# A SwiGLU feed-forward whose gate and up products are formed as 2 by 2 blocks in Strassen's form

## The chip, the core and the metric

The kernel runs on one NeuronCore of a Trainium2 chip. The metric is the device time of one execution in microseconds (us), the median of several runs. The engines are TensorE (PE in the rows, PEld for its weight loads), VectorE (DVE), ScalarE (ACT), GpSimd (POOL) and SyncE (SP), which issues most transfers. SBUF is the memory on the core; PSUM is the memory that TensorE accumulates in, eight banks `ps0` to `ps7`, of 128 rows by 512 f32 each.

## The reference

One decoder layer over 256 tokens with 2048 channels, f32 throughout:

```
a = rmsnorm(h, g_mix) ; z = a @ w_in            # 2048 x 5120
h = h + concat(attention(z), conv(z)) @ w_out
f = rmsnorm(h, g_ffn)
h = h + (silu(f @ w_gate) * (f @ w_up)) @ w_down   # d_ff = 5632
gte = sigmoid(rmsnorm(h, g_ple) @ w_pgate + b_pgate)
h = h + (p @ w_ple) * gte
out = rmsnorm(h, g_final)
```

The change lies in the fourth line. `w_gate` and `w_up` are 2048 by 5632, `w_down` is 5632 by 2048.

## The kernel before

**Splits.** Every f32 operand of a large product is split into two parts that TensorE multiplies as fp32r: `hi`, a rounded copy made by ScalarE (`split_hi`, L490), and `lo`, the f32 value less `hi`, made by VectorE (`split_lo`, L735) or, for some units ahead of the feed-forward, by GpSimd (L437). A product is then three matmuls, `hi*hi`, `hi*lo` and `lo*hi` (L1097 to L1099).

**Units.** Weights move in units called `m`: two blocks of 128 rows of one panel of 512 columns, 128 x 1024 elements in SBUF. Two units arrive in one transfer of 1 MB into one of four buffers `w_raw`; each unit is then split into one of four slots of `w_hi` and `w_lo`. The split of unit `m + 4` waits until TensorE is done with unit `m` (`slot_free`, on the semaphore `half_done`). A raw buffer is loaded anew when its second unit is split. In `tokens_by_columns` a unit costs TensorE 12 matmuls of 512 columns: two row blocks, two token tiles of 128, three products.

**The feed-forward.** The 5632 columns are 11 panels of 512. Panel 0's gate and up run ahead of the loop (units `FFN0` to `LOOP0 - 1`, 16 units). Each of the `LOOPS` = 10 iterations has `PER_LOOP` = 24 units: 8 of the next panel's gate, 8 of its up, and 8 of the present panel's `w_down` (four column panels, two units each). Silu of the gate (`swish_of`, L652), the product with up (`swiglu`, L959), turning the result by TensorE (`turn_act`, L1140) and splitting it lie between them; `add_panel` (L776) adds a down panel from PSUM to `h`. The norm's factor `rstd` is applied to the results of gate and up, so that the operand `nT` is x times the gain only. The last `w_down`, `w_ple` and `w_pgate` follow the loop.

**Order.** Each engine's program is written out by hand: at unit `m` an engine does its own work of that place, then its split for unit `m + 4`. Engines meet by semaphores alone. `by_pool` names the units whose `lo` is GpSimd's; in the feed-forward there are none.

## Time and profile before

| | |
|---|---|
| median of 3 runs | 1189.22 us (1189.06 to 1189.47) |
| time of the profiled execution | 1189.45 us |
| its span, first to last instruction | 1187.6 us |
| mean granted TensorE clock | 0.997 of 2.4 GHz |

The profile is one execution. Its span is 1.85 us shorter than its own time; the rest lies around the instructions. An engine's busy time counts its instructions from start to end, and consecutive instructions may overlap a little at their ends. The idle time in front of an instruction stands in brackets with what ended it.

### The profile page before, as it was taken

Reading aid. Unit: us, or ns where it says so; the run is one execution under the profiler, and the core shown is the slowest. Engines: PE = TensorE matmul, PEld = TensorE weight load, DVE = VectorE, ACT = ScalarE, POOL = GpSimd, SP = SyncE. Lnnn points to the kernel's source line nnn. Section 1 sums busy time; section 2 is a strip of 40 time slices with the busy share of each in tenths; the row PEclk is TensorE's granted clock in tenths of the full one; section 3 lists DMA queues with packets and bytes.
Section 4 is the critical chain, followed back from the end, with each engine's and each line's share of the span. In section 5 each row is a group of like instructions: output and inputs, shape, how many; then the busy total and the mean of one; then the engine's idle time right before and its main releaser. Section 6 shows DMA issues by size and latency. Waiting matters only on the chain.

```text
span 1187.6 us, 16327 instructions
## 1 busy us (share of the span) xinstructions
PE 1176.5 (99%) x6102; PEld 1010.6 (85%) x6102; DVE 728.4 (61%) x971; ACT 552.0 (46%) x692; POOL 110.8 (9%) x66
## 2 busy tenths in 40 slices
...
GB/s 343 204 178 177 178 178 179 163 157 163 193 180 265 192 181 197 188 194 195 179 194 192 179 209 177 194 194 178 209 178 191 198 179 191 196 178 177 186 169 71
DMA packets 111705, 223.30 MB, mean 188 GB/s; under 512 B 3785, under 2 KB 5009, under 8 KB 111408
## 3 DMA queue, kind: packets, MB, share of 16 engines
...
q10 hardware_dynamic: 464, 0.66, 0.2%
...
## 4 chain that ended last, share of the span: by engine, by line
PE 95%; issue 1%; DVE 1%; ACT 1%; POOL 1%; POOLq 0%; DVEq 0%; ACTq 0%
PE ps L1099 25%; PE ps L1097 25%; PE ps L1098 25%; PE ps L1131 5%; PE ps L1130 5%; PE ps L1132 5%; PE ps L1140 1%; PE ps L1106 0%; PE ps L1280 0%; ACT nT_hi L522 0%; ACT w_hi L490 0%; PE ps L1348 0%; PE ps L1350 0%; PE ps L1385 0%; PE ps L1349 0%
## 5 line engine op out<-in xcount | busy, mean ns | idle before, releaser
L735 DVE TENSOR_TENSOR w_lo<-w_raw,w_hi 128x1024 fp32r<-128x1024 f32 x370 | 458.7, 1241 | 431.0 <-ACT w_hi L490 430.4
L490 ACT ACTIVATE w_hi<-w_raw 128x1024 fp32r<-128x1024 f32 x406 | 430.2, 1060 | 590.9 <-PE ps L1099 494.0
L1097 PE MATMUL ps<-w_hi,nT_hi 128*128 128x512 f32 x864 | 339.2, 393 | 0.0
L1099 PE MATMUL ps<-w_hi,nT_lo 128*128 128x512 f32 x864 | 336.6, 390 | 0.0
L1098 PE MATMUL ps<-w_lo,nT_hi 128*128 128x512 f32 x864 | 336.4, 389 | 0.0
L1099 PEld LDWEIGHTS ps<-w_hi,nT_lo 128*128 128x128 f32 x864 | 162.2, 188 | 33.9
L1098 PEld LDWEIGHTS ps<-w_lo,nT_hi 128*128 128x128 f32 x864 | 162.3, 188 | 33.2
L1097 PEld LDWEIGHTS ps<-w_hi,nT_hi 128*128 128x128 f32 x864 | 162.3, 188 | 33.1
L1097 PE MATMUL ps<-w_hi,oT_hi 128*128 128x512 f32 x480 | 188.1, 392 | 0.0
L1099 PE MATMUL ps<-w_hi,oT_lo 128*128 128x512 f32 x480 | 187.0, 390 | 0.0
L1098 PE MATMUL ps<-w_lo,oT_hi 128*128 128x512 f32 x480 | 186.9, 389 | 0.0
L1130 PE MATMUL ps<-nT_hi,w_hi 128*128 128x256 f32 x496 | 141.3, 285 | 0.0
L1131 PE MATMUL ps<-nT_lo,w_hi 128*128 128x256 f32 x496 | 140.4, 283 | 0.0
L1132 PE MATMUL ps<-nT_hi,w_lo 128*128 128x256 f32 x496 | 140.4, 283 | 0.0
L1099 PEld LDWEIGHTS ps<-w_hi,oT_lo 128*128 128x128 f32 x480 | 90.1, 188 | 18.8
L1098 PEld LDWEIGHTS ps<-w_lo,oT_hi 128*128 128x128 f32 x480 | 90.2, 188 | 18.4
L1097 PEld LDWEIGHTS ps<-w_hi,oT_hi 128*128 128x128 f32 x480 | 90.2, 188 | 18.3
L437 POOL TENSOR_TENSOR w_lo<-w_raw,w_hi 128x1024 fp32r<-128x1024 f32 x36 | 86.5, 2403 | 185.4 <-ACT w_hi L490 185.4
L791 DVE SCALAR_TENSOR_TENSOR ps<-arena,taps,ps 128x256 f32<-128x256 f32 x232 | 94.8, 482 | 1.2 <-ACT ps L598 1.2
L1131 PEld LDWEIGHTS ps<-nT_lo,w_hi 128*128 128x128 f32 x496 | 95.2, 192 | 0.0
L1130 PEld LDWEIGHTS ps<-nT_hi,w_hi 128*128 128x128 f32 x496 | 95.2, 192 | 0.0
L1132 PEld LDWEIGHTS ps<-nT_hi,w_lo 128*128 128x128 f32 x496 | 95.2, 192 | 0.0
(162 smaller groups left out, 573.8 us busy)
## 6 DMA issues: line engine op xcount, KB each, us to landing
...
```

The costliest lines, as they stand in the source:

```text
L437: nc.gpsimd.tensor_tensor(w_lo[:, m % SLOTS], w_raw[:, (m // 2) % RAW, rows], w_hi[:, m % SLOTS].bitcast(F32), ALU.subtract).then_inc(lo_r ...
L490: nc.scalar.activation(slot_of(m)[0], w_raw[:, (m // 2) % RAW, rows], ACT.Copy).then_inc(hi_ready, 1)
L735: nc.vector.tensor_tensor(lo, w_raw[:, (m // 2) % RAW, rows], hi.bitcast(F32), ALU.subtract).then_inc(lo_ready, 1)
L791: ins = nc.vector.scalar_tensor_tensor(dst, u[:, c, tap:tap + T], taps[:, c, tap:tap + 1], conv_sum(c), ALU.mult, ALU.add)
L1097: nc.tensor.matmul(banks[t][:, :], x_hi[:, k, rows], w_hi[:, s, k], start=start, stop=False)
L1098: nc.tensor.matmul(banks[t][:, :], x_hi[:, k, rows], w_lo[:, s, k], start=False, stop=False)
L1099: ins = nc.tensor.matmul(banks[t][:, :], x_lo[:, k, rows], w_hi[:, s, k], start=False, stop=stop)
L1130: nc.tensor.matmul(dst, w_hi[:, s, k, cols], x_hi[:, k], start=start, stop=False, skip_group_check=True)
L1131: nc.tensor.matmul(dst, w_hi[:, s, k, cols], x_lo[:, k], start=False, stop=False, skip_group_check=True)
L1132: ins = nc.tensor.matmul(dst, w_lo[:, s, k, cols], x_hi[:, k], start=False, stop=stop, skip_group_check=True)
L1140: ins = nc.tensor.transpose(banks[k // 2][:, at:at + P], src[:, t, c * NP + k * P:c * NP + (k + 1) * P], ident[:, :])
```

## The change

A quad is four weight blocks: rows `2i` and `2i + 1` of gate and of up, for the same 512 columns. With x's two row blocks and two token tiles this is a 2 by 2 block product. It was eight block products; in Strassen's form (Winograd's variant) it is seven, P1 to P7, each for 128 tokens only. For this

- GpSimd forms four sums of weights a quad (`weight_sums`: one instruction over two blocks, two over one block each), two quads ahead;
- ScalarE and VectorE split seven blocks a quad and not eight: units of 2, 1, 2 and 2 blocks. Each split block now serves three matmuls of 512 columns, where it served six;
- x is multiplied by its norm's factor first. `join_x` on GpSimd adds `nT_hi` and `nT_lo`, `normalise` on VectorE multiplies, `x_sums` on GpSimd forms four sums a quad, and all is split (`a_hi`, `a_lo`, `s_hi`, `s_lo`), once, in units `FFN0 + 7` to `LOOP0 - 1`;
- after the eighth quad ScalarE and VectorE combine the seven products (L1213) and VectorE multiplies by silu (L1268);
- the down units keep their products. Their `lo` is GpSimd's for four units of eight (`POOL_DOWN`), VectorE's for the others. Their banks are `DOWN_BANKS`;
- the rows for the end (`b_rows`, `gf_rows`) are loaded after the loop. An iteration has 40 units of unequal size: 32 of quads and 8 of down.

```diff
+POOL_DOWN = (4 * QUADS + 2, 4 * QUADS + 3, 4 * QUADS + 6, 4 * QUADS + 7)
+TURN_HALF_AT = (1, 3)
+RB1_AT = FFN0 + 6
+NORMAL_AT = [RB1_AT + 1 + i // 2 for i in range(QUADS)]
+A_AT = [max(RB1_AT + 2 + i, FFN0 + 2 * i + 3) for i in range(QUADS - 1)] + [LOOP0 - 1]
+S_AT = [RB1_AT + 3 + i for i in range(QUADS - 1)] + [LOOP0 - 1]
...
 def by_pool(m):
+    if LOOP0 <= m < PLE0:
+        return (m - LOOP0) % PER_LOOP in POOL_DOWN
     return 8 <= m < POOL_UNTIL and (m % 4 == 3 or m % 2 == 1 and m >= POOL_HALF)
 def lo_count(m, it=0):
-    return sum(by_pool(i) == by_pool(m) for i in range(m + 1)) + PER_LOOP * it
+    each = len(POOL_DOWN) if by_pool(m) else PER_LOOP - len(POOL_DOWN)
+    return sum(by_pool(i) == by_pool(m) for i in range(m + 1)) + each * it
+def quad_unit(e, i, u):
+    return LOOP0 + PER_LOOP * e + 4 * i + u
...
+        P1, P2, P3, P4, P5, P6, P7, SPARE = ps[2], ps[3], ps[4], ps[6], ps[5], ps[1], ps[0], ps[7]
+        DOWN_BANKS = [(SPARE, P1), (P2, P6), (SPARE, P1), (P6, P4)]
...
+        def source_of(m):
+            if LOOP0 <= m < PLE0:
+                j = (m - LOOP0) % PER_LOOP
+                if j < 4 * QUADS:
+                    i, unit = j // 4, j % 4
+                    raw = w_raw[:, i % RAW]
+                    return (raw[:, 0:4:3], raw[:, 2:3], w_sums(i)[:, 0:2], w_sums(i)[:, 2:4])[unit]
+                return w_raw[:, (j - 4 * QUADS) // 2 % RAW, 2 * (m % 2):2 * (m % 2) + 2]
+            return w_raw[:, (m // 2) % RAW, 2 * (m % 2):2 * (m % 2) + 2]
+        def in_slot(m, ap):
+            one = LOOP0 <= m < PLE0 and (m - LOOP0) % PER_LOOP < 4 * QUADS and m % 4 == 1
+            return ap[:, 0:1] if one else ap
...
+            def load_quad(i, cols):
+                raw = w_raw[:, i % RAW]
+                sp.dma_start(raw[:, 0:4:3], w_gate_v[:, 2 * i:2 * i + 2, cols]).then_inc(quad_ready[i % RAW], 16)
+                sp.dma_start(raw[:, 1:3], w_up_v[:, 2 * i:2 * i + 2, cols]).then_inc(quad_ready[i % RAW], 16)
+            def quad_split(i, it):
+                sp.wait_ge(lo_ready, lo_count(quad_unit(0, i, 3), it))
+            def load_down(c, rows):
+                sp.dma_start(w_raw[:, c], w_down_v[:, rows, c * NP:(c + 1) * NP]).then_inc(raw_ready[c], 16)
+            for i in range(QUADS):
+                slot_split(n)
+                load_quad(i, slice(0, NP))
+                n += 1
+            for i in range(RAW):
+                slot_split(n)
+                load_quad(i, slice(NP, 2 * NP))
+                n += 1
+            def feed_forward(it, last):
+                for i in range(RAW, QUADS):
+                    quad_split(i - RAW, it)
+                    load_quad(i, bass.ds(it * NP + NP, NP))
                 for c in range(4):
-                    load(n + 8 + c, w_down_v[:, bass.ds(it * 4, 4), c * NP:(c + 1) * NP], it)
+                    quad_split(c + RAW, it)
+                    load_down(c, bass.ds(it * 4, 4))
+                if not last:
+                    for i in range(RAW):
+                        slot_split((LOOP0 + 4 * QUADS) // 2 + RAW + i, it)
+                        load_quad(i, bass.ds(it * NP + 2 * NP, NP))
+            with sp.Fori(0, LOOPS - 1) as it:
+                feed_forward(it, False)
+            feed_forward(LOOPS - 1, True)
...
+            def join_x(i):
+                pool.wait_ge(nT_ready, 4 + i // 2 + 1)
+                nc.gpsimd.tensor_tensor(x_norm(i), nT_hi[:, 2 * i:2 * i + 2].bitcast(F32), nT_lo[:, 2 * i:2 * i + 2].bitcast(F32),
+                                        ALU.add).then_inc(x_joined, 1)
+            def x_sums(i):
+                pool.wait_ge(x_normal, i + 1)
+                if i >= 2:
+                    pool.wait_ge(s_ready, i - 1)
+                x, out_s = x_norm(i), s_raw(i)
+                a11, a12, a21, a22 = x[:, 0, 0:P], x[:, 1, 0:P], x[:, 0, P:T], x[:, 1, P:T]
+                nc.gpsimd.tensor_tensor(out_s[:, 0], a21, a22, ALU.add).then_inc(s_step, 1)
+                nc.gpsimd.tensor_tensor(out_s[:, 2], a11, a21, ALU.subtract).then_inc(s_step, 1)
+                pool.wait_ge(s_step, 4 * i + 1)
+                nc.gpsimd.tensor_tensor(out_s[:, 1], out_s[:, 0], a11, ALU.subtract).then_inc(s_step, 1)
+                pool.wait_ge(s_step, 4 * i + 3)
+                nc.gpsimd.tensor_tensor(out_s[:, 3], a12, out_s[:, 1], ALU.subtract).then_inc(s_step, 1)
+            def weight_sums(e, i, it=0):
+                q = QUADS * e + i
+                pool.wait_ge(quad_ready[i % RAW], 32 * (2 + 2 * e + i // 4 + 1) + 64 * it)
+                raw, sums_of = w_raw[:, i % RAW], w_sums(i)
+                before_it = quad_unit(e, i, 0) - (8 if i >= 2 else 16)
+                if e == 0 and i < 2:
+                    pool.wait_ge(a_ready, (4, 6)[i])
+                    pool.wait_ge(s_ready, (4, 6)[i])
+                else:
+                    pool.wait_ge(lo_ready, lo_count(before_it + 2, it))
+                nc.gpsimd.tensor_tensor(sums_of[:, 0:2], raw[:, 1:3], raw[:, 0:2], ALU.subtract).then_inc(w_sum_ready, 1)
+                if not (e == 0 and i < 2):
+                    pool.wait_ge(lo_ready, lo_count(before_it + 3, it))
+                pool.wait_ge(w_sum_ready, 3 * q + 1 + 3 * QUADS * it)
+                nc.gpsimd.tensor_tensor(sums_of[:, 2], raw[:, 2], sums_of[:, 0], ALU.subtract).then_inc(w_sum_ready, 1)
+                pool.wait_ge(w_sum_ready, 3 * q + 2 + 3 * QUADS * it)
+                nc.gpsimd.tensor_tensor(sums_of[:, 3], raw[:, 3], sums_of[:, 2], ALU.subtract).then_inc(w_sum_ready, 1)
...
+            for i in range(6):
+                join_x(i)
             root(1, 2)
+            for i in range(6, QUADS):
+                join_x(i)
+            for i in range(QUADS):
+                x_sums(i)
+            for i in range(2):
+                weight_sums(0, i)
+            def feed_forward(it, last):
+                for i in range(2, QUADS):
+                    weight_sums(0, i, it)
+                split_lo(LOOP0 + POOL_DOWN[0], it)
+                split_lo(LOOP0 + POOL_DOWN[1], it)
+                if not last:
+                    weight_sums(1, 0, it)
+                split_lo(LOOP0 + POOL_DOWN[2], it)
+                split_lo(LOOP0 + POOL_DOWN[3], it)
+                if not last:
+                    weight_sums(1, 1, it)
...
+            def normalise(i):
+                ve.wait_ge(x_joined, i + 1)
+                ve.wait_ge(down_read, 7)
+                nc.vector.tensor_tensor(x_norm(i), x_norm(i), along_tokens(2), ALU.mult).then_inc(x_normal, 1)
+            def a_lo(i):
+                ve.wait_ge(a_hi_ready, i + 1)
+                hi, lo = a_parts(i)
+                nc.vector.tensor_tensor(lo, x_norm(i), hi.bitcast(F32), ALU.subtract).then_inc(a_ready, 1)
+            def s_lo(i):
+                ve.wait_ge(s_hi_ready, i + 1)
+                hi, lo = s_parts(i)
+                nc.vector.tensor_tensor(lo, s_raw(i), hi.bitcast(F32), ALU.subtract).then_inc(s_ready, 1)
...
+            def add_down(c, it):
+                ve.wait_ge(half_done, LOOP0 + 4 * QUADS + 2 * (c + 1) + PER_LOOP * it)
+                ve.wait_ge(down_read, 2 * (c + 1) + 8 * it)
+                for t in range(TT):
+                    cols = slice(c * NP, (c + 1) * NP)
+                    nc.vector.tensor_tensor(h[:, t, cols], DOWN_BANKS[c][t][:, :], h[:, t, cols], ALU.add).then_inc(down_read, 1)
...
+                    if t == 4 * QUADS - 2:
+                        ve.wait_ge(product_copied, 1 + 2 * it)
+                        combine(swish[:, 0], p1_sum, P2[:, :])
+                    if t == 4 * QUADS:
+                        ve.wait_ge(half_done, LOOP0 + t + PER_LOOP * it)
+                        combine(u2_sum, p1_sum, P6[:, :])
+                        ve.wait_ge(product_copied, 2 + 2 * it)
+                        ve.wait_ge(combined, 2 + 7 * it)
+                        combine(u3_sum, u2_sum, P7[:, :])
+                        combine(p1_sum, p5_sum, P3[:, :])
+                        ve.wait_ge(combined, 3 + 7 * it)
+                        combine(swish[:, 1], u3_sum, P4[:, :])
+                    if t == 4 * QUADS + 1:
+                        ve.wait_ge(actT_turned, 2 + 2 * it)
+                        ve.wait_ge(combined, 4 + 7 * it)
+                        combine(act[:, 0], u2_sum, p1_sum)
+                        combine(act[:, 1], u3_sum, p5_sum)
+                    if t == 4 * QUADS + 3:
+                        ve.wait_ge(combined, 7 + 7 * it)
+                        ve.wait_ge(swish_ready, 4 + 2 * it)
+                        for tile in range(TT):
+                            ins = nc.vector.tensor_tensor(act[:, tile], act[:, tile], swish[:, tile], ALU.mult)
+                        ins.then_inc(act_ready, 1)
+                    if t in (4 * QUADS + 2, 4 * QUADS + 4, 4 * QUADS + 6):
+                        add_down((t - 4 * QUADS) // 2 - 1, it)
+                    if last and t >= PER_LOOP - AHEAD:
+                        split_lo(PLE0 + t - (PER_LOOP - AHEAD))
+                    elif not by_pool(LOOP0 + t + AHEAD):
+                        split_lo(LOOP0 + t + AHEAD, it)
+                add_down(3, it)
...
+            def quad(i, it):
+                a_hi, a_lo = a_parts(i)
+                s_hi, s_lo = s_parts(i)
+                a11, a12, a22 = ((a_hi[:, k, tok], a_lo[:, k, tok]) for k, tok in ((0, slice(0, P)), (1, slice(0, P)), (1, slice(P, T))))
+                s1, s2, s3, s4 = ((s_hi[:, k], s_lo[:, k]) for k in range(4))
+                def product(bank, x, unit, f):
+                    s = unit
+                    nc.tensor.matmul(bank[:, :], x[0], w_hi[:, s, f], start=i == 0, stop=False)
+                    nc.tensor.matmul(bank[:, :], x[0], w_lo[:, s, f], start=False, stop=False)
+                    return nc.tensor.matmul(bank[:, :], x[1], w_hi[:, s, f], start=False, stop=i == QUADS - 1)
+                pe.wait_ge(a_ready, i + 1)
+                pe.wait_ge(s_ready, i + 1)
+                arrived(quad_unit(0, i, 0), it)
+                if i == 0:
+                    pe.wait_ge(down_read, 6 + 8 * it)
+                product(P1, a11, 0, 0)
+                product(P2, a12, 0, 1).then_inc(half_done, 1)
+                arrived(quad_unit(0, i, 1), it)
+                product(P3, s4, 1, 0).then_inc(half_done, 1)
+                arrived(quad_unit(0, i, 2), it)
+                product(P5, s1, 2, 0)
+                if i == 0:
+                    pe.wait_ge(swish_ready, 1 + 2 * it)
+                product(P7, s3, 2, 1).then_inc(half_done, 1)
+                arrived(quad_unit(0, i, 3), it)
+                if i == 0:
+                    pe.wait_ge(swish_ready, 2 + 2 * it)
+                    pe.wait_ge(down_read, 7 + 8 * it)
+                product(P6, s2, 3, 0)
+                if i == 0:
+                    pe.wait_ge(down_read, 8 + 8 * it)
+                product(P4, a22, 3, 1).then_inc(half_done, 1)
...
+            def feed_forward(it):
+                for i in range(QUADS):
+                    for half in range(2):
+                        if i == TURN_HALF_AT[half]:
+                            turn_act(half, it)
+                    quad(i, it)
                 for c in range(4):
-                    pe.wait_ge(panel_read, Q_DOWN + c - 1 + 4 * it)
+                    if c == 0:
+                        pe.wait_ge(actT_ready, 2 + 2 * it)
+                        pe.wait_ge(product_copied, 1 + 2 * it)
+                    if c == 1:
+                        pe.wait_ge(combined, 2 + 7 * it)
+                    if c == 2:
+                        pe.wait_ge(down_read, 10 + 8 * it)
+                    if c == 3:
+                        pe.wait_ge(combined, 5 + 7 * it)
+                        pe.wait_ge(down_read, 12 + 8 * it)
                     for k in range(2):
                         rows = slice(2 * k, 2 * k + 2)
-                        tokens_by_columns(LOOP0 + 16 + 2 * c + k, pair_of(Q_DOWN + c), oT_hi[:, rows], oT_lo[:, rows], k == 0, k == 1, it)
+                        tokens_by_columns(LOOP0 + 4 * QUADS + 2 * c + k, DOWN_BANKS[c], oT_hi[:, rows], oT_lo[:, rows], k == 0, k == 1, it)
```

**VectorE in an iteration.** Of the kernel before, the last units of the panel's up, `swiglu`, and the first down units (L731 rows set a register for a wait):

```order
L731 REGISTER_ALU
L735 TENSOR_TENSOR w_lo<-w_raw,w_hi 128x1024
L957 REGISTER_ALU
L959 SCALAR_TENSOR_TENSOR arena<-ps,rstd,arena 128x512 x2
L731 REGISTER_ALU
L735 TENSOR_TENSOR w_lo<-w_raw,w_hi 128x1024
...
L983 ISA
L776 TENSOR_TENSOR h<-ps,h 128x512 x2
```

And of the changed kernel, two quads in the middle of the iteration (`arena` holds the weight sums; units 0 and 1 of a quad come from `w_raw`, units 2 and 3 from the sums):

```order
L954 TENSOR_TENSOR w_lo<-w_raw,w_hi 128x1024
L951 REGISTER_ALU
L954 TENSOR_TENSOR w_lo<-w_raw,w_hi 128x512
L951 REGISTER_ALU
L954 TENSOR_TENSOR w_lo<-arena,w_hi 128x1024
L951 REGISTER_ALU
L954 TENSOR_TENSOR w_lo<-arena,w_hi 128x1024
L951 REGISTER_ALU
L954 TENSOR_TENSOR w_lo<-w_raw,w_hi 128x1024
L1182 REGISTER_ALU
L1184 TENSOR_TENSOR oT_lo<-ps,oT_hi 128x512
```

A panel of gate and up had 16 splits of 1024 elements on VectorE; it now has 24 of 1024 and 8 of 512.

**GpSimd from the last split ahead of the feed-forward on.** Of the kernel before:

```order
L437 TENSOR_TENSOR w_lo<-w_raw,w_hi 128x1024 x3
L431 TENSOR_TENSOR rstd<-msq,power 128x2 x2
L474 TENSOR_TENSOR h<-h,arena 128x512 x6
```

Of the changed kernel, one quad's sums inside the loop, and the first two down units behind quad 7's sums:

```order
L576 TENSOR_TENSOR arena<-w_raw 128x1024
L578 REGISTER_ALU
L579 REGISTER_ALU
L580 TENSOR_TENSOR arena<-w_raw,arena 128x512
L581 REGISTER_ALU
L582 TENSOR_TENSOR arena<-w_raw,arena 128x512
L540 ISA
L343 REGISTER_ALU
L542 TENSOR_TENSOR w_lo<-w_raw,w_hi 128x1024
```

GpSimd had nothing between its two `rstd` instructions; it now has eight such groups and four splits in every iteration.

## Rows read from the trace of the kernel before

**Rows 1.** The page: busy time, share of the span, instructions of each engine.
```profile
PE 1176.5 (99%) x6102; PEld 1010.6 (85%) x6102; DVE 728.4 (61%) x971; ACT 552.0 (46%) x692; POOL 110.8 (9%) x66
```

**Rows 2.** The page: the chain that ended last, by engine and by line.
```profile
PE 95%; issue 1%; DVE 1%; ACT 1%; POOL 1%; POOLq 0%; DVEq 0%; ACTq 0%
```

**Rows 3.** Timeline of TensorE in the loop: start us, us, instruction, count.
```profile
461.09 0.39 PE L1097 MATMUL ps<-w_hi,nT_hi 128*128 128x512 f32 x1
...
461.77 0.39 PE L1097 MATMUL ps<-w_hi,nT_hi 128*128 128x512 f32 x1
...
462.45 1.03 PE L1140 MATMUL ps<-ident,arena 128*128 128x128 f32 x8
463.24 0.48 PE L1097 MATMUL ps<-w_hi,nT_hi 128*128 128x512 f32 x1
```

**Rows 4.** Timeline of ScalarE: two of the ten iterations' silu, eight iterations apart.
```profile
480.84 1.25 ACT L652 ACTIVATE arena<-ps,rstd 128x512 f32<-128x512 f32 x2
...
1010.39 1.25 ACT L652 ACTIVATE arena<-ps,rstd 128x512 f32<-128x512 f32 x2
```

**Rows 5.** Groups by line and form: busy us, mean ns, idle before and releaser.
```profile
L490 ACT ACTIVATE w_hi<-w_raw 128x1024 fp32r<-128x1024 f32 x406 | 430.2, 1060 | 590.9 <-PE ps L1099 494.0 <-PE ps L1132 90.6 <-PE ps L1350 4.3
L735 DVE TENSOR_TENSOR w_lo<-w_raw,w_hi 128x1024 fp32r<-128x1024 f32 x370 | 458.7, 1241 | 431.0 <-ACT w_hi L490 430.4
L743 DVE TENSOR_TENSOR w_lo<-w_raw,w_hi 128x512 fp32r<-128x512 f32 x4 | 2.7, 690 | 1.1 <-ACT w_hi L509 1.1
L437 POOL TENSOR_TENSOR w_lo<-w_raw,w_hi 128x1024 fp32r<-128x1024 f32 x36 | 86.5, 2403 | 185.4 <-ACT w_hi L490 185.4
L461 POOL TENSOR_TENSOR arena<-arena 128x512 f32<-128x512 f32 x2 | 2.5, 1298 | 3.0 <-ACT arena L623 3.0
```

**Rows 6.** Timeline of GpSimd and VectorE around 276 us.
```profile
274.89 1.29 POOL L464 TENSOR_TENSOR arena<-arena 128x512 f32<-128x512 f32 x1
276.13 2.39 POOL L437 TENSOR_TENSOR w_lo<-w_raw,w_hi 128x1024 fp32r<-128x1024 f32 x1
...
274.97 1.28 DVE L776 TENSOR_TENSOR h<-ps,h 128x512 f32<-128x512 f32 x2
276.17 3.43 DVE L735 TENSOR_TENSOR w_lo<-w_raw,w_hi 128x1024 fp32r<-128x1024 f32 x1
```

**Rows 7.** The same two engines around 281 us.
```profile
280.43 2.40 POOL L437 TENSOR_TENSOR w_lo<-w_raw,w_hi 128x1024 fp32r<-128x1024 f32 x1
...
281.32 2.58 DVE L735 TENSOR_TENSOR w_lo<-w_raw,w_hi 128x1024 fp32r<-128x1024 f32 x1 [0.46 <-ACT w_hi L490]
```

**Rows 8.** The same two engines behind 1144 us.
```profile
1144.87 3.91 POOL L474 TENSOR_TENSOR h<-h,arena 128x512 f32<-128x512 f32 x2 [17.85 <-ACT junk L502]
...
1143.03 2.35 DVE L735 TENSOR_TENSOR w_lo<-w_raw,w_hi 128x1024 fp32r<-128x1024 f32 x2
1146.17 1.46 DVE L735 TENSOR_TENSOR w_lo<-w_raw,w_hi 128x1024 fp32r<-128x1024 f32 x1 [0.78 <-ACT w_hi L490]
1147.55 3.45 DVE L735 TENSOR_TENSOR oT_lo<-w_raw,oT_hi 128x1024 fp32r<-128x1024 f32 x2
```

**Rows 9.** The same two engines around 160 us.
```profile
159.54 1.30 POOL L446 TENSOR_TENSOR group_sum<-arena 128x512 f32<-128x512 f32 x1
160.91 1.60 POOL L448 TENSOR_TENSOR group_sum<-group_sum 128x256 f32<-128x256 f32 x1
...
160.59 1.33 DVE L735 TENSOR_TENSOR w_lo<-w_raw,w_hi 128x1024 fp32r<-128x1024 f32 x1 [3.29 <-ACT w_hi L490]
```

**Rows 10.** Windows: from:to, length, busy (count) by engine, clock, DMA share, GB/s.
```profile
12.00:16.00 4.00, 4.00 (x36) 4.00 (x35) 2.58 (x3) 2.68 (x6) 0.00 (x0) 1.00 1.05 393
...
392.00:1044.00 652.00, 652.00 (x2918) 540.80 (x2917) 360.96 (x353) 271.79 (x277) 0.00 (x0) 1.00 0.59 190
...
1176.00:1180.00 4.00, 2.25 (x19) 2.04 (x18) 1.20 (x3) 0.42 (x1) 0.00 (x0) 1.00 0.00 0
1180.00:1187.00 7.00, 0.00 (x0) 0.00 (x0) 2.00 (x7) 1.12 (x2) 0.55 (x1) 0.52 0.43 150
```

275 lines of the change are left out of this document (179 added, 96 removed).

## The prediction, made before the changed kernel had run

> **What bounds the kernel now.** The page first: TensorE is busy for 1176.5 us of 1187.6, VectorE for 61% of the span, ScalarE for 46%, GpSimd for 9% [rows 1]. A busy TensorE alone proves little, so the chain of waits comes next: 95% of it is TensorE's [rows 2]. In the loop consecutive matmuls of 512 columns start (461.77 - 461.09) / 3 = 0.2267 us apart [rows 3], without a gap, so a unit of 12 costs 2.72 us. An iteration has 24 units, 65.3 us, and 8 transposes, 463.24 - 462.45 = 0.8 us [rows 3]: 66.1. The distance of silus that lie eight iterations apart gives (1010.39 - 480.84) / 8 = 66.2 us [rows 4]. So in the ten iterations, 662 us, time is the number of matmuls. ScalarE waits there for TensorE to free a slot, VectorE for ScalarE [rows 5]; neither is waited for. GpSimd did nothing at all in the loop [rows 10].
>
> **What the change takes away.** A quad's 7 products of 3 matmuls are 21 where there were 24. An iteration has 8 x 21 + 96 = 264 matmuls where it had 288: 59.9 us, with the transposes 60.7, so 5.5 us less, and 55 us over the loop. This is all it can gain.
>
> **What it adds, engine by engine, first as if each were alone.** In a quad TensorE needs 21 x 0.2267 = 4.76 us. VectorE splits three units of 1024 and one of 512: back to back two of 1024 take 2.35 us [rows 8], a distance of 1.15, and one of 512 takes 0.69 [rows 5]: 4.1 us. ScalarE: 3 x 1.06 [rows 5] and about 0.6 for the half unit, an estimate from the 1.06, 3.8 us. GpSimd: one sum of 1024 and two of 512, no row has these but the same instruction on tiles of these sizes takes 2.40 and 1.30 [rows 5]: 5.0 us a quad, 40 an iteration, and four splits of 2.40 more, 49.6 in all. Each fits under 60.7. Alone, they would leave TensorE the bound.
>
> **But VectorE and GpSimd do not run side by side.** This is the step that decides. At 276.13 GpSimd begins a split of 2.39 us, to 278.52. VectorE begins one at 276.17 that takes 3.43 us where the mean is 1.24; it ends at 279.60, 1.08 behind GpSimd's end [rows 6]. Again: GpSimd to 282.83, VectorE's split 2.58 long, to 283.90, 1.07 behind [rows 7]. Again at 160.84 and 161.92, 1.08 behind, and here the other side shows as well: GpSimd's next, 256 elements, issued at 160.91, ends at 162.51, 0.59 behind VectorE [rows 9]. Behind 1144 us the two alternate: VectorE's split ends at 1147.63; GpSimd's second of 512 ends at 1148.78, 1.15 behind it; VectorE's next two, issued at 1147.55, end at 1151.00, 2.22 behind that [rows 8]. In each of these pairs one engine stood still until the other's instruction was over. What VectorE's instructions have in common is two inputs from SBUF. Where one input is in PSUM nothing happens: two `add_panel` instructions beside GpSimd's from 274.97 took 1.28 together, 0.64 each [rows 6].
>
> Before, this cost nothing, as GpSimd had 110.8 us of work [rows 1] and its splits fell between VectorE's. Now the sums and `lo` splits both read two tensors in SBUF. What one instruction holds is read from these rows: VectorE 1.08 for 1024 elements, so 0.54 for 512; GpSimd 1.15 for 512; for 1024 between 1.15 + 2 x (1.15 - 0.59) = 2.27 (two more steps of 256) and the free 2.40, I take 2.33. A quad then holds
>
> - VectorE 3 x 1.08 + 0.54 = 3.78
> - GpSimd 2.33 + 2 x 1.15 = 4.63
>
> together 8.4 us, against TensorE's 4.76. Nothing in the program orders the two engines so that one's turn could fall in the other's wait: there is no such wait. GpSimd sums for quad i + 2 while VectorE splits quad i + 1, each only two quads or one ahead, so both run at the same rate. For the handovers I add up to 0.1 us for each of seven, 0 to 0.7, and take 0.2: 8.6 us a quad, 68.8 for eight. ScalarE (3.8) and TensorE (4.76) then wait.
>
> The rest of an iteration's holding: GpSimd's four splits 4 x 2.33 = 9.3, VectorE's four 4 x 1.08 = 4.3, and its four of 512 on two SBUF tiles (two sums of products, two by silu) 2.2, in all 15.8 us. The two sums for the next panel are among the eight quads counted. `add_down` and the sums with a bank in PSUM hold nothing, and TensorE's 96 down matmuls (21.8 us) are covered by this and those two quads. When GpSimd is through with quad 7's sums, VectorE splits the last ones at TensorE's pace, 4.76 us with 3.78 held; that leaves about 1.6 us unused over one and a half quads. An iteration: 68.8 + 15.8 + 1.6 = 86.2 us, so 20.0 more than 66.2, and 200 us over ten.
>
> **Ahead of the loop.** Between `FFN0 + 7` and `LOOP0` TensorE has 9 units, 24.5 us. VectorE has 9 splits and 8 `normalise`, 8 `a_lo`, 8 `s_lo` of 512, holding 9 x 1.08 + 24 x 0.54 = 22.7; GpSimd has 32 sums of 128 elements, by the step from 512 to 256 in the rows about 0.3 to 0.36 each, so 11, and the first two quads' sums, which the loop's count above has already. 22.7 + 11 = 34 against 24.5: 9 us. There is a chain besides: ScalarE at `FFN0 + 14` waits for the first sum, which stands behind `x_sums(7)` on GpSimd, which waits for `s_lo(5)`. Queued behind it on ScalarE are the last `s_hi`, `a_hi` and all the loop's splits. I take 5 us for it: 14 in all, bounds 5 and 25. The joins of x lie where GpSimd was idle. Combining the products sits beside the down matmuls, of which the first pair (5.4 us) covers what bank P6 waits for. The later load of `b_rows` is covered by the eight last down units.
>
> **The sum.** 1187.6 + 200 + 14 = 1401.6 us span, 1403.5 with the 1.85 around it; the median of the runs was 0.2 lower. I predict 1403.
>
> **Rivals.**
>
> *The clock falls (0.09).* TensorE would be busy for 4.8 us in 8.6 of a quad, in pieces with gaps of one to two microseconds. In the trace the clock stood at 1.00 in a stretch of 4 us with TensorE busy for 2.25, and was down to 1.2 GHz, 0.52 over the stretch, only where it did nothing at all [rows 10]. That speaks for 2.4 GHz. No matmul here ran at 1.2; doubling the distance bounds it: 264 x 0.453 + 1.6 = 121 us an iteration, 1189 + 548 + 14 = about 1750 us; with half of the time at it, about 1580.
> The Trainium skill, TensorE: Matmul & The Clock Gate, "A second HAM failure mode: psum-queue depth-cycling", tells of a kernel whose short idles between groups of matmuls make the clock swing though no idle is long; by that rule this rival is what would happen, by the row above it isn't, and I go by the row.
>
> *No blocking, and faster (0.03).* If the sums on GpSimd ran beside the splits, TensorE would stay the bound: 60.7 us an iteration, 55 saved. Ahead of the loop VectorE has 9 x 1.15 + 24 x 0.6 = 25 us for 24.5, say 5 lost with the chain: 1189 - 55 + 5 = 1139. It decides from the point where blocking costs under 0.7 us a quad (4.76 less VectorE's 4.1). For it speaks that GpSimd's 36 splits have a mean of 2.40 us and VectorE's 370 one of 1.24 [rows 5]; but few of them met, and in each meeting in the rows one stood still.
>
> *Handing over costs more (0.05).* Under alternation at every instruction, 0.3 us more for each of seven would give 10.5 a quad, 101 an iteration, about 1555. The rows show 1.07, 1.08 and 1.15 behind the other's end, which leaves little room for that.
>
> *Transfers come late (0.02).* A quad needs 1 MB in 8.6 us, 122 GB/s; 393 were moved at the start, 190 in the loop [rows 10]. Two half loads for one could cost a microsecond a quad, but only beside the holding. If it did, 1480.
>
> **How the numbers follow.** The forecast's mechanism has 0.81. Its lower end: 2.27 for 1024, no handover, no unused time: 8 x 8.35 + 15.6 = 82.4 an iteration, 5 ahead: 1189.5 + 162 + 5 = 1357. Its upper end: 9.1 a quad, 90.2 an iteration, 25 ahead: 1189.5 + 240 + 25 = 1455. I widen that a little upwards, for the sign of an unseen wait: 1358 to 1465. A measurement of this kernel tells about 0.2% from no change. Slower by more has 0.96 (all but one of the cases), faster by more 0.03, within it 0.01.
>
> **What would show it.** VectorE's splits of 1024 with a mean near 2.2 us or more and not 1.24, GpSimd's sums of 1024 above 2.40, and the two never at work on SBUF pairs at once; an iteration of 86 us by the distance of its silus; TensorE idle for some 40% of a quad, waiting for VectorE's `lo`, with the clock at 1.00. Splits of 1.24 beside sums would refute the blocking, matmuls more than 0.4 us apart inside a product would show the clock, and ScalarE waiting for DMA the transfers. I am wrong in size if one handover takes longer than in these rows, or if a wait that I take as covered (a bank, a weight sum) stands in line with the holding.

## The result, and the profile of the changed kernel

The changed kernel takes 1398.47 us (median of 4 runs, 1395.84 to 1398.50), the kernel before 1189.35 (1189.06 to 1189.86) on the same chip: ratio 1.1752, 95% interval 1.1738 to 1.1767. The forecast was 1403, from 1358 to 1465. The profiled execution took 1398.44 us, its span is 1396.6.

The page of the changed kernel, its busy time and the chain that ended last:
```profile
PE 1196.5 (86%) x5866; PEld 961.6 (69%) x5866; DVE 1204.6 (86%) x1186; ACT 697.5 (50%) x888; POOL 796.0 (57%) x386
PE 65%; DVE 20%; issue 10%; POOL 2%; ACT 2%; DVEq 0%; POOLq 0%; ACTq 0%
```
The trace has 236 matmuls fewer than before (the program has 24 fewer in each of ten iterations, 240; a few records can be missing), and TensorE's share of the chain fell from 95% [rows 2] to 65%; VectorE holds 20% of it. Busy time misleads here: VectorE's 1204.6 us hold its turns as well as its work, since an instruction that stands still counts as busy. The groups by line and form show it (busy us in all, mean ns of one):
```profile
L954 DVE TENSOR_TENSOR w_lo<-w_raw,w_hi 128x1024 fp32r<-128x1024 f32 x250 | 458.0, 1834 | 133.2 <-ACT w_hi L671 132.3
L576 POOL TENSOR_TENSOR arena<-w_raw 128x1024 f32<-128x1024 f32 x80 | 244.3, 3054 | 89.8 <-DVE w_lo L954 82.6 <-DMA w_raw<-in_w_up 7.2
L1213 DVE TENSOR_TENSOR arena<-arena 128x512 f32<-128x512 f32 x20 | 38.1, 1945 | 0.0
L1213 DVE TENSOR_TENSOR arena<-arena,ps 128x512 f32<-128x512 f32 x50 | 31.6, 682 | 0.4
```
The last two are the same sum on VectorE, of the same size: with both inputs in SBUF 1.95 us, with one of them in PSUM 0.68.

All ten silus of P1 + P2 (the view of one line: durations ns, first and last start):
```profile
L890 ACT ACTIVATE arena<-arena x10: 632/634/635, 471.1 to 1241.1; 128x512 f32<-128x512 f32 x10
```
So an iteration is (1241.1 - 471.1) / 9 = 85.56 us where it was 66.2 [rows 4]. Ten times the difference is 193.6 of the 209.0 us between the spans; 15.4 lie outside the loop's pace.

One quad in the middle of an iteration; the timelines of GpSimd, VectorE and TensorE (of TensorE only the starts after a wait):
```profile
700.77 3.31 POOL L576 TENSOR_TENSOR arena<-w_raw 128x1024 f32<-128x1024 f32 x1 [1.16 <-DVE w_lo L954]
704.17 2.15 POOL L580 TENSOR_TENSOR arena<-w_raw,arena 128x512 f32<-128x512 f32 x1
706.39 1.61 POOL L582 TENSOR_TENSOR arena<-w_raw,arena 128x512 f32<-128x512 f32 x1
709.17 3.32 POOL L576 TENSOR_TENSOR arena<-w_raw 128x1024 f32<-128x1024 f32 x1 [1.17 <-DVE w_lo L954]
...
698.39 3.44 DVE L954 TENSOR_TENSOR w_lo<-arena,w_hi 128x1024 fp32r<-128x1024 f32 x2
701.75 5.11 DVE L954 TENSOR_TENSOR w_lo<-w_raw,w_hi 128x1024 fp32r<-128x1024 f32 x2
706.79 3.44 DVE L954 TENSOR_TENSOR w_lo<-arena,w_hi 128x1024 fp32r<-128x1024 f32 x2
...
700.75 0.50 PE L1600 MATMUL ps<-w_hi,oT_hi 128*128 128x512 f32 x1 [1.26 <-DVE w_lo L954]
705.23 0.50 PE L1600 MATMUL ps<-w_hi,nT_hi 128*128 128x512 f32 x1 [1.46 <-DVE w_lo L954]
709.15 0.50 PE L1600 MATMUL ps<-w_hi,oT_hi 128*128 128x512 f32 x1 [1.26 <-DVE w_lo L954]
```
The quad returns after 709.17 - 700.77 = 8.40 us on all three engines. GpSimd's sum of 1024 ends at 712.49, 2.26 behind VectorE's pair that ends at 710.23; its sum of 512 ends at 708.00, 1.14 behind VectorE's split of 512 (706.86). With VectorE's 1.08 and 0.54 the holds make 3 x 1.08 + 0.54 + 2.26 + 2 x 1.15 = 8.34: nothing is idle but 0.06 us. TensorE waits twice a quad.

The Trainium skill, SBUF — State Buffer, "Who interferes with whom", says that a VectorE instruction with two SBUF inputs contends with a GpSimd instruction that reads SBUF and not with one that only writes. This trace agrees with the first half, by 8.40 against 8.34 us. The first experiment below tests the second half, and the second one takes one of VectorE's two inputs out of SBUF.

In the down stage there is a wait that the forecast doesn't have. TensorE, then VectorE; and windows (from:to, length, busy of PE, PEld, DVE, ACT, POOL, clock, DMA share, GB/s) of this place, of the quads, and of the loop's beginning:
```profile
654.30 0.79 PE L1390 MATMUL ps<-w_hi,oT_hi 128*128 128x512 f32 x1 [3.31 <-DVE h L1221]
654.89 0.63 PE L1391 MATMUL ps<-w_lo,oT_hi 128*128 128x512 f32 x1
655.32 0.63 PE L1392 MATMUL ps<-w_hi,oT_lo 128*128 128x512 f32 x1
...
646.18 4.58 DVE L1213 TENSOR_TENSOR arena<-arena 128x512 f32<-128x512 f32 x2
650.69 2.29 DVE L954 TENSOR_TENSOR w_lo<-w_raw,w_hi 128x1024 fp32r<-128x1024 f32 x1
652.90 1.28 DVE L1221 TENSOR_TENSOR h<-ps,h 128x512 f32<-128x512 f32 x2
...
654.00:660.00 6.00, 5.70 (x19) 4.63 (x20) 5.95 (x6) 1.06 (x1) 6.00 (x3) 0.74 0.69 197
668.00:718.00 50.00, 35.86 (x140) 24.01 (x139) 49.98 (x29) 25.08 (x28) 39.88 (x18) 1.00 0.39 126
400.00:420.00 20.00, 8.27 (x23) 5.70 (x24) 17.58 (x11) 9.30 (x13) 16.83 (x9) 0.54 0.16 52
```
TensorE's third column block of down waits 3.31 us for the first `add_down`, which stands on VectorE behind two sums of `arena` tiles (4.58 us for holds of 1.1) and a split, all in turns with GpSimd. Behind the wait six matmuls start 0.43 us apart (655.32 - 654.89), where it was 0.23: the granted clock is 0.50 there, 1.2 GHz. Seven of the ten iterations have such a wait, of 3.31 to 3.34 us, with 55 slow matmuls behind them; the others wait less and keep the clock.

### The profile page after: what moved, and what is told of

The parts are those of the page before. It is cut to its first block, busy times and chain, and to the rows that moved or that the text cites. A ratio compares the mean times of both kernels' runs of the same rounds, so it can differ in the third digit from the quotient of the medians.

```text
span 1396.6 us, 17976 instructions
## 1 busy us (share of the span) xinstructions
PE 1196.5 (86%) x5866; PEld 961.6 (69%) x5866; DVE 1204.6 (86%) x1186; ACT 697.5 (50%) x888; POOL 796.0 (57%) x386
## 4 chain that ended last, share of the span: by engine, by line
PE 65%; DVE 20%; issue 10%; POOL 2%; ACT 2%; DVEq 0%; POOLq 0%; ACTq 0%
DVE w_lo L954 16%; PE ps L1390 10%; PE ps L1392 10%; PE ps L1391 10%; PE ps L1600 7%; PE ps L1602 6%; PE ps L1601 6%; PE ps L1423 4%; PE ps L1424 4%; PE ps L1425 4%; DVE h L1221 2%; ACT w_hi L671 1%; DVE oT_lo L1184 1%; PE ps L1433 1%; PE ps L1588 1%
## 5 line engine op out<-in xcount | busy, mean ns | idle before, releaser
L954 DVE TENSOR_TENSOR w_lo<-w_raw,w_hi 128x1024 fp32r<-128x1024 f32 x330 | 568.9, 1738 | 136.8 <-ACT w_hi L671 136.0
L671 ACT ACTIVATE w_hi<-w_raw 128x1024 fp32r<-128x1024 f32 (+1 forms) x406 | 389.3, 974 | 429.6 <-PE ps L1392 209.5
L542 POOL TENSOR_TENSOR w_lo<-w_raw,w_hi 128x1024 fp32r<-128x1024 f32 x76 | 194.1, 2558 | 283.1 <-ACT w_hi L671 199.2
L576 POOL TENSOR_TENSOR arena<-w_raw 128x1024 f32<-128x1024 f32 x80 | 244.3, 3054 | 89.8 <-DVE w_lo L954 82.6
L954 DVE TENSOR_TENSOR w_lo<-arena,w_hi 128x1024 fp32r<-128x1024 f32 x160 | 256.4, 1631 | 25.5 <-ACT w_hi L671 25.4
L671 ACT ACTIVATE w_hi<-arena 128x1024 fp32r<-128x1024 f32 x160 | 170.0, 1063 | 209.8 <-PE ps L1602 168.2
L1390 PE MATMUL ps<-w_hi,oT_hi 128*128 128x512 f32 x480 | 194.2, 405 | 27.8 <-DVE h L1221 27.7
L1391 PE MATMUL ps<-w_lo,oT_hi 128*128 128x512 f32 x480 | 191.6, 399 | 0.0
L1600 PE MATMUL ps<-w_hi,oT_hi 128*128 128x512 f32 x240 | 106.8, 445 | 77.3 <-DVE w_lo L954 69.4
L580 POOL TENSOR_TENSOR arena<-w_raw,arena 128x512 f32<-128x512 f32 x80 | 157.5, 1969 | 17.0 <-DVE w_lo L954 11.2
L1600 PE MATMUL ps<-w_hi,nT_hi 128*128 128x512 f32 x210 | 88.9, 423 | 70.9 <-DVE w_lo L954 70.9
L582 POOL TENSOR_TENSOR arena<-w_raw,arena 128x512 f32<-128x512 f32 x80 | 136.3, 1704 | 6.3
L1600 PEld LDWEIGHTS ps<-w_hi,nT_hi 128*128 128x128 f32 x210 | 39.5, 188 | 97.9 <-DVE w_lo L954 81.0
L1391 PEld LDWEIGHTS ps<-w_lo,oT_hi 128*128 128x128 f32 x480 | 93.2, 194 | 19.2
```

What stands on the lines that cost most here:

```text
L542: nc.gpsimd.tensor_tensor(w_lo[:, m % SLOTS], source_of(m), w_hi[:, m % SLOTS].bitcast(F32), ALU.subtract).then_inc(lo_ready_pool, 1)
L576: nc.gpsimd.tensor_tensor(sums_of[:, 0:2], raw[:, 1:3], raw[:, 0:2], ALU.subtract).then_inc(w_sum_ready, 1)
L580: nc.gpsimd.tensor_tensor(sums_of[:, 2], raw[:, 2], sums_of[:, 0], ALU.subtract).then_inc(w_sum_ready, 1)
L671: nc.scalar.activation(in_slot(m, slot_of(m)[0]), source_of(m), ACT.Copy).then_inc(hi_ready, 1)
L954: nc.vector.tensor_tensor(in_slot(m, lo), source_of(m), in_slot(m, hi).bitcast(F32), ALU.subtract).then_inc(lo_ready, 1)
L1390: nc.tensor.matmul(banks[t][:, :], x_hi[:, k, rows], w_hi[:, s, k], start=start, stop=False)
```

## The experiments

Each was timed beside the kernel before, which gave medians of 1189.46 to 1189.53 us; the first two ran twice, the others four or five times. "An iteration" is read from the silus, as above.

**GpSimd writes and doesn't read.** Left out: the weight sums' values.
```diff
+nc.gpsimd.tensor_tensor(sums_of[:, first, 0:2], power[:, :], power[:, :], ALU.subtract).then_inc(filled, 1)
+for b in range(first, first + blocks):
+    for at in range(0, NP, PIECE):                  # PIECE = 64
+        lead = 2 if at == 0 and b == first else 0
+        ins = nc.gpsimd.memset(sums_of[:, b, at + lead:at + PIECE], 0.01)
...
-nc.gpsimd.tensor_tensor(sums_of[:, 0:2], raw[:, 1:3], raw[:, 0:2], ALU.subtract).then_inc(w_sum_ready, 1)
+fill(sums_of, 0, 2)            # and so the two sums of one block
```


> The changed kernel, with GpSimd's three weight sums of a quad replaced by memsets of 64 columns over the same tiles, each group led by one subtraction of two columns that carries the wait (left out: the sums themselves, so the products are not the reference's). GpSimd stays at work for about 4.5 us a quad, at the same places and with the same waits; it only reads nothing. Theory of turns (a VectorE instruction with two inputs in SBUF and a GpSimd instruction that reads SBUF exclude each other): VectorE's splits fall to 1.23 us, an iteration to about 61 to 63 us, the time to 1150 to 1175. Rival, GpSimd's work and its chain of waits are simply too long: nothing changes, 1385 to 1400. Rival, any GpSimd access to SBUF takes turns, writes too: 8.3 us a quad, 1385 to 1400, and the splits stay near 1.7 us.


Measured 1151.87 us (1151.84 to 1151.91), ratio 0.9684 (0.9665 to 0.9704); an iteration (994.6 - 445.1) / 9 = 61.06 us. VectorE's splits from `arena` have a mean of 1.22 us again, so memsets beside them held nothing. The 16 memsets for a sum of 1024 take 1.44 us, shorter than the sum, though with the small subtractions a quad's group still takes about 4.5 us; so this run alone doesn't quite divide reading from length.

**VectorE reads one input from PSUM.** Left out: the true low parts in the loop, and P7's own bank.
```diff
+if LOOP0 + 4 <= m < PLE0 or it is not 0:
+    other = ps[0][:, :].unsqueeze(1).broadcast_to([P, in_slot(m, lo).shape[1], NP])
+else:
+    other = in_slot(m, hi).bitcast(F32)
-nc.vector.tensor_tensor(in_slot(m, lo), source_of(m), in_slot(m, hi).bitcast(F32), ALU.subtract).then_inc(lo_ready, 1)
+nc.vector.tensor_tensor(in_slot(m, lo), source_of(m), other, ALU.subtract).then_inc(lo_ready, 1)
```


> The changed kernel, with VectorE's splits in the loop taking their second input from a PSUM bank and not from w_hi; product P7 is added into P3's bank so that this bank is free (left out: the true lo parts and P7 apart, so the result is not the reference's). GpSimd's work, every count and every wait stay. Theory of turns, with two inputs in SBUF as its condition: splits of 1.23 us, GpSimd's sums 2.35 and 1.3, an iteration 61 to 63 us, 1150 to 1175 us. Rival, GpSimd's chain of sums is too long by itself: 1385 to 1400. Rival, any VectorE instruction takes turns with GpSimd: 1385 to 1400.


Measured 1160.49 us (1160.22 to 1160.77), ratio 0.9757 (0.9737 to 0.9776); an iteration (1003.3 - 453.2) / 9 = 61.12 us. Groups of this run:
```profile
L576 POOL TENSOR_TENSOR arena<-w_raw 128x1024 f32<-128x1024 f32 x80 | 196.1, 2451 | 20.6 <-DVE w_lo L958 13.1 <-DMA w_raw<-in_w_up 7.5
L958 DVE TENSOR_TENSOR w_lo<-arena,ps 128x1024 fp32r<-128x1024 f32 x158 | 190.2, 1219 | 41.2 <-ACT w_hi L671 37.0
```
Both engines do all their instructions, of the same sizes, and each runs at its free pace: 2.45 and 1.22 us. GpSimd has the same sums to do here and the time still falls to 1160 us, so neither the length of its chain nor the amount of work was what stood in the way, but VectorE's second SBUF input. Both runs put an iteration at 61.1 us, where the forecast had 60.7 for TensorE alone.

**The weight sums on VectorE.**
```diff
-nc.gpsimd.tensor_tensor(sums_of[:, 0:2], ...)   # and the two of 512
+nc.vector.tensor_tensor(sums_of[:, 0:2], ...)   # after every fourth split
```


> The changed kernel, with the weight sums on VectorE, in its own order behind the split of the same place; GpSimd keeps the four down splits and x's sums. Theory of turns: a quad needs on VectorE 4.1 us of splits and 1.15 + 2 x 0.62 of sums, with the waits 6.6 us, in place of 8.4 by turns; an iteration about 71 to 74 us, the time 1255 to 1295 us, so faster than the changed kernel although VectorE does it all, and slower than the kernel before. Rival, GpSimd's help is worth its time: VectorE with more work is slower, above 1400.


Measured 1304.20 us (1303.78 to 1305.91), ratio 1.0969 (1.095 to 1.0987). One engine with all of the work is 94 us faster than two that take turns; but the time is 9 us above the range, an iteration (1146.8 - 457.1) / 9 = 76.6 us where 71 to 74 were expected. VectorE's timeline, first a quad's sums, then the down stage's:
```profile
652.69 1.22 DVE L1172 TENSOR_TENSOR arena<-w_raw 128x1024 f32<-128x1024 f32 x1
653.94 0.69 DVE L1174 TENSOR_TENSOR arena<-w_raw,arena 128x512 f32<-128x512 f32 x1
...
659.29 1.22 DVE L1172 TENSOR_TENSOR arena<-w_raw 128x1024 f32<-128x1024 f32 x1
...
695.09 3.20 DVE L1172 TENSOR_TENSOR arena<-w_raw 128x1024 f32<-128x1024 f32 x1
698.33 2.77 DVE L1174 TENSOR_TENSOR arena<-w_raw,arena 128x512 f32<-128x512 f32 x1
```
A quad takes 659.29 - 652.69 = 6.60 us, as expected, so the excess isn't in the quads. In the down stage, beside GpSimd's remaining splits, two sums cost 5.97 us, not 1.91, some 40 us in ten iterations. That this is the whole excess isn't shown: TensorE's clock also fell in this run, as told below.

**No split of down on GpSimd.** `POOL_DOWN = ()`; VectorE has four splits more, GpSimd four fewer.

> The changed kernel, with the four down units of an iteration that GpSimd splits given to VectorE. Theory of turns: 2.26 us held becomes 1.08 to 1.15, 4.6 us an iteration, and TensorE's wait of 3.3 us for add_down(0) with its stretch at the lower clock behind it goes at least in part: 1353 to 1378 us. Rival, those splits lie beside the down matmuls and cost nothing: 1395 to 1400.


Measured 1426.68 us (1426.06 to 1427.21), ratio 1.1996 (1.1976 to 1.2016): a clear miss. The holds got shorter by 4 x 1.2 us, the iteration longer: (1268.5 - 471.0) / 9 = 88.6. GpSimd's timeline and TensorE's waits:
```profile
652.18 2.40 POOL L576 TENSOR_TENSOR arena<-w_raw 128x1024 f32<-128x1024 f32 x1 [14.90 <-DMA w_raw<-in_w_up]
PE ps L1385 <- DVE h L1216: 55.9, 10, 6.6
```
Between quad 7's sums and the next panel's, GpSimd waits for a transfer into a raw buffer. Two of its four splits had filled 4.9 us of that time in the changed kernel; now VectorE has all four, in the stretch where TensorE waits for VectorE's `add_down`, and that wait doubled from 27.7 to 55.9 us. A sum of holds bounds the iteration from below; where they can lie decides the rest.

**The first `add_down` earlier**, ahead of the two sums that make `act`; and then **the second one too**, ahead of the products with swish.
```diff
 if t == 4 * QUADS + 1:
+    add_down(0, it)
     combine(act[:, 0], u2_sum, p1_sum)
 if t == 4 * QUADS + 3:
+    add_down(1, it)               # in the second of the two runs
     nc.vector.tensor_tensor(act[:, tile], act[:, tile], swish[:, tile], ALU.mult)
```


> The changed kernel with one move on VectorE: the first add of down's output (two instructions that read PSUM) stands ahead of the two sums of arena tiles that make act, instead of behind them and behind the next split. In the trace of the changed kernel TensorE waits 3.3 us for it in each iteration, and the six matmuls behind the wait run at 0.43 us instead of 0.23. Theory A, the wait is a matter of order alone: all of 3.3 + 1.3 us comes back ten times, 1352 to 1368 us. Theory B, VectorE and GpSimd are nearly back to back in the down stage and the iteration's length is set by their turns: the wait goes, but the first quads wait longer, since GpSimd's sums for the third quad start at most 1.9 us earlier: 1378 to 1395 us. I hold B. Slower than 1400 if the split of down unit 37 comes too late.

> The changed kernel with both of the first adds of down's output moved on VectorE: the first ahead of the two sums that make act, the second ahead of the two products of act with swish. In the run with only the first moved, TensorE's wait of 3.3 us in the down stage went from the third column block to the fourth, where it waited 3.6 us for the second add, queued behind the two products (5.66 us in turns with GpSimd). With both moved, if that wait and the slow matmuls behind it are all that the down stage loses, 4.5 to 5 us come back ten times: 1350 to 1360 us. If GpSimd's sums for the third quad, which end no earlier, set when the quads can go on, the time stays within 1375 to 1400 us. I hold the second.


Measured 1402.76 us (1402.39 to 1403.17), ratio 1.1794 (1.1774 to 1.1814), and 1388.05 (1387.71 to 1388.26), ratio 1.1669 (1.1649 to 1.1688); iterations of 85.99 and 84.43 us. TensorE's waits for `add_down` (us in total, times, longest) in the one and in the other:
```profile
PE ps L1391 <- DVE h L1221: 31.8, 9, 3.8
PE ps L1602 <- DVE h L1221: 27.8, 9, 3.3
```
L1391 is the down product, L1602 the first product of the next panel. The wait of 3.3 us went from the third column block to the fourth, and from there to the next panel's first bank. It isn't a term of its own: the two engines are nearly back to back there, and the order only chooses who is late. The first expectation took 3.3 + 1.3 us for each of ten iterations; the trace of the changed kernel has 27.7 us of the wait in all, and the 55 slow matmuls cost 55 x 0.2 = 11 us more. Of these 39 us, 10 came back. The expectation for the first (1378 to 1395) missed by 8 us upwards, that for the second held.

**Fewer quads in seven products.** Can a part of the gain be kept? A quad in eight products adds into four banks of the other form; P5's goes to both up halves, so P3's takes the difference of the token halves (in formulas, not the code):
```
+if i not in SEVEN:             # SEVEN = (0, 2, 5, 7), (0, 4, 7) or (0, 7)
+    P2 += a11 B11 + a12 B21;  P4 += a21 B11 + a22 B21
+    P5 += a21 B12 + a22 B22;  P3 += (a11 - a21) B12 + (a12 - a22) B22
```


> Only quads 0, 2, 5 and 7 of a panel in seven products; the other four in the usual eight, added into the banks of P2, P4, P5 and P3 (P3 takes the difference of the two token halves, so that no eighth bank is needed). TensorE has 12 matmuls fewer in an iteration than the kernel before (2.7 us). Turns theory, by the holds measured in the changed kernel: 4 x 8.34 for the quads in seven products, 4 x 2.16 for the others, 8 splits of down 13.4, two pairs of arena sums 2.2: 57.6 us, below TensorE's 63.5 us; so TensorE's pace sets the iteration, VectorE's splits of over 2 us are still seen but covered, and the time is about 1165 us (1155 to 1185). Rival: the four slots of split weights can't carry one quad's 3.6 us of lateness, and each quad in seven products costs it as in the changed kernel, about 3 us: 1300 us.

> As with four quads, but only quads 0, 4 and 7 in seven products: 9 matmuls fewer in an iteration than the kernel before (2.0 us), turns 51.4 us of 64.1. Turns theory: about 1170 us (1162 to 1184), some 5 us above four of eight if that one is at TensorE's pace, below it if four of eight still waits. Rival (no carrying over): about 1270 us.

> Only quads 0 and 7 in seven products: 6 matmuls fewer in an iteration than the kernel before (1.4 us). Turns theory: about 1178 us (1172 to 1187). Rival (no carrying over): about 1240 us. Four, three and two together: if TensorE's pace sets all three, the times step by about 7 us in this order.


Measured 1281.31, 1279.40 and 1241.03 us, ratios 1.0782 (1.0764 to 1.08), 1.0757 (1.0739 to 1.0775) and 1.0436 (1.0419 to 1.0453). All miss, 54 to 96 us above their ranges and near the rival's 1300, 1270 and 1240. Iterations take 73.8, 74.5 and 70.7 us, that is 10.4, 10.5 and 5.9 above TensorE's own 276, 279 and 282 matmuls, or 2.6, 3.5 and 3.0 for each quad in seven products. With (0, 7) an iteration is 70.7 us, though TensorE's 282 matmuls and the transposes need 282 x 0.2267 + 0.8 = 64.7 and the holds, counted as in the expectation for four quads, 45. TensorE's waits there (us in total, times, longest) show where the rival is right and where not: more than half stand in the down stage, again at `add_down`:
```profile
PE ps L1413 <- DVE h L1244: 24.5, 13, 3.3
PE ps L1623 <- DVE w_lo L976: 16.0, 21, 5.3
```
So next, no weight sum in the down stage, by quads 3 and 7, and 3, 5 and 7, with both `add_down` early (the down stage's last bank is P7's then, not P4's):
```diff
-SEVEN = (0, 7)
+SEVEN = (3, 7)                 # or (3, 5, 7)
-weight_sums(1, SEVEN[0], it)   # on GpSimd between the splits of down
```


> Only quads 3 and 7 of a panel in seven products, GpSimd's sums for both computed while the quads run and none in the down stage, both adds moved ahead as in the run above. Against the run with quads 0 and 7 (70.7 us an iteration, of which TensorE's matmuls need 64.8 us) this takes away what stood in turns beside the sums of act in the down stage: the wait for the first add (2.5 us), the slow matmuls behind it (about 1.3 us) and the waits for split weights (1.6 us). Turns theory: 65.0 to 66.3 us an iteration, 1176 to 1192 us, at or a little under the kernel before. Rival: the sums in the down stage weren't the matter, and the same waits appear elsewhere: 1225 to 1245 us.

> As the run before it, with quads 3, 5 and 7 in seven products (64.1 us of matmuls an iteration). Turns theory: 1172 to 1195 us, better than quads 3 and 7 if VectorE keeps up within the quads (turns of 3 x 8.34 + 5 x 2.16 = 35.8 us against 43.3 us of TensorE). Rival: 1260 to 1285 us, as the run with quads 0, 4 and 7.


Measured 1226.69 (1225.56 to 1229.96), ratio 1.032 (1.0302 to 1.0337), and 1251.79 (1249.94 to 1253.15), ratio 1.0519 (1.0501 to 1.0536); iterations of 68.73 and 71.17 us. Quads 3 and 7 are 14 us better than 0 and 7, and 3, 5 and 7 are 28 us better than 0, 4 and 7; but both lie above their ranges, the first at its rival's figure (1225 to 1245), the second 8 us below its rival's. So the sums in the down stage were a part of the matter. The largest part of TensorE's waits that was left is for split weights, in many small pieces. In these runs a quad in eight products used three slots, and its slot of 1024 came free 2.7 us before its next use (12 matmuls of 0.2267); ScalarE's half (1.06) and VectorE's (1.23) with their signals fill that, and any turn of GpSimd is late. Last run: four units of 512, one for each slot, each free 18 matmuls or 4.1 us before its next use.
```diff
-return (raw[:, 0:4:3], raw[:, 2:3], raw[:, 1:2])[unit]
+return (raw[:, 1:2], raw[:, 2:3], raw[:, 0:1], raw[:, 3:4])[unit]
```


> Quads 3 and 7 in seven products as two runs above, but the quads in eight products split their weights in four units of 512 columns, one to each of the four slots, instead of one of 1024 and two of 512 in three slots. In the run before this one a 1024-wide slot came free 2.7 us before its next use, which is what ScalarE's half and VectorE's half take, so that each turn with GpSimd made TensorE wait 0.1 to 1.5 us; now 4.1 us lie between for each unit. If those waits are the 3.4 us an iteration that stood above TensorE's own 65.3 us, 65.5 to 67 us an iteration and 1195 to 1212 us: still no faster than the kernel before, since 14 us ahead of the loop stay. Rival: four splits instead of three cost VectorE as many more turns, and the time stays within 1220 to 1240 us.


Measured 1194.91 us (5 runs, 1194.67 to 1195.89), ratio 1.0046 (1.0033 to 1.006): 0.1 us under the expected range, and far from the rival's. TensorE's longest group of waits in the run with three slots, and then the silus and TensorE's waits with four:
```profile
PE ps L1628 <- DVE w_lo L969: 17.9, 20, 1.7
```
```profile
L901 ACT ACTIVATE arena<-arena x10: 632/632/634, 443.9 to 1032.8; 128x512 f32<-128x512 f32 x10
PE ps L1624 <- DVE arena L1189: 5.3, 1, 5.3
PE ps L1745 <- DVE h L1233: 2.8, 1, 2.8
PE ps L1624 <- DVE h L1233: 1.8, 4, 0.5
```
The waits for split weights are gone. (The run changes two things, the time for which a slot is free and the size of a split, whose hold at 512 is half of that at 1024; which of them counts isn't shown.) An iteration is (1032.8 - 443.9) / 9 = 65.43 us, 0.77 shorter than before the change, at last a gain inside the loop; 7.7 us in ten, against 13.0 outside the loop's pace (1192.9 - 1187.6 = 5.3), where TensorE still waits 5.3 us at the loop's beginning for a bank: VectorE multiplies panel 0's silu and up out of it (L1189) only behind the last `lo` parts of x and a split. No version that does all of the work is faster than the kernel before.

## Why the prediction was right, step by step

- **What it can gain.** Forecast 60.7 us an iteration for TensorE alone; 61.06 and 61.12 where the turns were taken away. Right, and shown.
- **The turns.** Shown: with one of VectorE's inputs in PSUM, and all else in place, the time falls by 238 us. What the rival without blocking describes is what happens only then; its 1139 is near the 1152 and 1160 of the first two runs.
- **A quad.** 8.6 forecast, 8.40 measured. The holds were right to 0.1 us (GpSimd's 1024 2.26, not 2.33); a handover costs 0.06 in all, not 0.2.
- **The rest of an iteration.** 15.8 of holds and 1.6 unused forecast; 85.56 - 8 x 8.40 - 15.8 = 2.6 unused. The two misses, -1.6 and +1.0, partly cancel: 85.56 for 86.2. That is luck of 1 us an iteration, not of the mechanism.
- **"Covered" in the down stage.** This sentence was the weak one. TensorE does wait there, 3.3 us in seven of ten iterations, and its clock falls behind the wait. The forecast survived because the holds fill all but 2.6 us of an iteration, so that nearly all of that time was paid for as turns already; moving the wait, twice, changed the time by +4 and -10 us. That it can be paid twice is what the run with no GpSimd splits of down shows (+28 us).
- **Ahead of the loop.** 14 forecast, 15.4 measured by the pace of the loop. The chain behind `x_sums(7)` was right in its main link. The first weight sum starts at 398.96, right behind the last sum of x, and ScalarE has waited 6.10 us for it; TensorE waits 7.64 and 6.80 us in the first quad, and its clock is 0.54 over 20 us. But `x_sums(7)` didn't wait for `s_lo(5)`, which had ended 1.2 us before: GpSimd was late by its own work and turns. A sum of 128 elements, priced at 0.3 to 0.36 us, takes 0.45 alone and 0.8 to 1.4 in turns. How the 15.4 divide between turns, chain and clock no run tells.
- **Signs to look for.** They held in the quads. GpSimd's sum of 1024 has a mean of 3.05, TensorE is idle for (8.40 - 4.76) / 8.40 = 43% of a quad, the clock is 1.00, and VectorE's three splits of 1024 in a quad take 3.42 us for the first and 3.44 for the two from `arena` (shown above), 2.29 each:
```profile
676.55 3.42 DVE L954 TENSOR_TENSOR w_lo<-w_raw,w_hi 128x1024 fp32r<-128x1024 f32 x1
680.50 1.18 DVE L954 TENSOR_TENSOR w_lo<-w_raw,w_hi 128x512 fp32r<-128x512 f32 x1
```
  Over the whole run the mean is less than the forecast's 2.2: 1.83 for the 250 from `w_raw`, of which some 130 lie outside the loop, and 1.63 for the 160 from `arena`. A sign of this kind needs its stretch named. Two splits from `arena` in a row share one turn of GpSimd, and the last quad of a panel meets none, as GpSimd has finished by then.
- **The clock rival.** In the quads of the changed kernel, with waits of 1.3 and 1.5 us, the clock stood at 1.00 for 50 us; in the loop it fell only behind the waits of 3.3 us. Giving this rival little was right here, but other runs show that it was closer than the text makes it: with the weight sums on VectorE (1304 us) seven or eight matmuls start 0.43 us apart behind a wait of 1.3 to 1.7 us in a quad (and a short one of 0.17 after it), eleven times, and behind four waits of 2.56 us:
```profile
663.21 0.50 PE L1613 MATMUL ps<-w_hi,oT_hi 128*128 128x512 f32 x1 [1.71 <-DVE w_lo L943]
...
664.35 0.80 PE L1613 MATMUL ps<-w_hi,oT_hi 128*128 128x512 f32 x1 [0.17 <-DVE w_lo L943]
664.94 0.63 PE L1614 MATMUL ps<-w_lo,oT_hi 128*128 128x512 f32 x1
665.37 0.63 PE L1615 MATMUL ps<-w_hi,oT_lo 128*128 128x512 f32 x1
```
  106 matmuls are slow there after 415 us, 21 us of TensorE's time in all; what part of it reached the total isn't shown. With quads 0, 2, 5 and 7 in seven products the clock fell behind a wait of 2.24 us (838.70), and one of 2.23 us in the changed kernel (996.92) had no slow matmul behind it. So the length of one wait doesn't tell whether the clock falls.
